# Seven products for eight in the feed-forward stage, and an early projection for the second embedding layer

## The diff under test

Feed-forward: the weight matrix, cut in 2 by 2 blocks of slabs, and the activations, cut in features and in halves of tokens, are multiplied by one level of Strassen's scheme in Winograd's form. GpSimd forms four sums of weight blocks per step, VectorE forms four differences of activation blocks and combines seven products, ScalarE copies the first product out of PSUM. A step is one pair of gate or up slabs (22 steps, each product 4 matmuls) or four down slabs (4 steps, each product 11 matmuls). The loops of the stage are unrolled. Second embedding layer: its projection has slabs of its own, is computed on TensorE at the end of the routing block, and is copied by ScalarE to SBUF, where it waits until embedding layer 1.

```diff
-Q_MOE = Q_OUT1 + KD
+Q_PP = Q_OUT1 + KD
+Q_MOE = Q_PP + 2
...
-        def out_block(q0, name, rhs, nxt):
+        def out_block(q0, name, rhs, nxt, count=RING):
...
-                    if nxt:
-                        prefetch(sp, q0 + KD, nxt)
+                    prefetch(sp, q0 + KD, nxt, count)
...
+        halves = (slice(0, HALF), slice(HALF, T))
+        PRODUCTS = ("P1", "P2", "P6", "P5", "P7", "P3", "P4")
+        sum_ready, diff_ready, sub_mm, p1_copied, sub_read = map(signal, (
+            "sum_ready", "diff_ready", "sub_mm", "p1_copied", "sub_read"))
+
+        def sub_psum(x, name):
+
+            n = (7 * x + PRODUCTS.index(name)) % 8
+            return ps[n // 2][:, 512 * (n % 2):512 * (n % 2) + HALF]
+
+        def sub_product(pe, x, name, lhs, kt, rhs):
+
+            for k in range(kt):
+                mm = pe.matmul(sub_psum(x, name), lhs[:, k * P:(k + 1) * P], rhs(k), start=k == 0, stop=k == kt - 1)
+            return mm
+
+        def weight_sums(pool, out, a11, a12, a21, a22):
+
+            ready = sum_ready.count
+            sum_ready.on(pool.tensor_tensor(out(0), a21, a22, ALU.add))
+            pool.wait_ge(sum_ready.sem, ready + 1)
+            sum_ready.on(pool.tensor_tensor(out(1), out(0), a11, ALU.subtract))
+            sum_ready.on(pool.tensor_tensor(out(2), a11, a21, ALU.subtract))
+            pool.wait_ge(sum_ready.sem, ready + 2)
+            sum_ready.on(pool.tensor_tensor(out(3), a12, out(1), ALU.subtract))
+
+        def token_diffs(dve, S, b11, b12, b21, b22, t1, t2, t3, signals):
+
+            S(dve.tensor_tensor(t1, b12, b11, ALU.subtract), signals[0])
+            S(dve.tensor_tensor(t2, b22, t1, ALU.subtract), signals[1])
+            S(dve.tensor_tensor(t3, b22, b12, ALU.subtract), signals[2])
+            S(dve.tensor_tensor(b12, b21, t2, ALU.subtract), signals[3])
+
         def ffn_block(gain):
...
+            PAIRS, KH, KU = KF // 2, KF // 2, KD // 2
+            NX = 2 * PAIRS
...
+            late = PRODUCTS[2:]
+            order = [(0, "P1"), (0, "P2"), (1, "P1"), (1, "P2")] + [(x, n) for x in (0, 1) for n in late] \
+                + [(x, n) for x in range(2, NX) for n in PRODUCTS]
...
+                @block.gpsimd
+                def _(pool):
+                    for x in range(NX):
+                        q = Q_GU + 2 * x
+                        wait_slab(pool, q)
+                        wait_slab(pool, q + 1)
+                        if x >= 2:
+                            pool.wait_ge(slab_used.sem, Q_GU + 2 * (x - 2) + 1)
+                        w1, w2 = slot(q), slot(q + 1)
+                        weight_sums(pool, lambda n: sums(x, n), w1[:, 0:512], w1[:, 512:D], w2[:, 0:512], w2[:, 512:D])
+                    for d in range(KU):
+                        q = Q_DN + 4 * d
+                        for n in range(4):
+                            wait_slab(pool, q + n)
+                        pool.wait_ge(slab_used.sem, q - 1 if d else q)
+                        weight_sums(pool, dsums, *[slot(q + n)[:, 0:SLAB] for n in range(4)])
...
+                    for x, name in order:
+                        q = Q_GU + 2 * x
+                        if name == "P1":
+                            wait_slab(pe, q)
+                            if x >= 2:
+                                pe.wait_ge(sub_read.sem, sub_read.at(7 * (x - 1)))
+                            for k in range(KU):
+                                if x == 0:
+                                    pe.wait_ge(u_ready.sem, u_ready.at(k + 1))
+                                mm = pe.matmul(sub_psum(x, name), slot(q)[:, k * P:(k + 1) * P], lo[:, k, halves[0]],
+                                               start=k == 0, stop=k == KU - 1)
+                            sub_mm.on(mm)
+                        elif name == "P2":
+                            if x:
+                                pe.wait_ge(p1_copied.sem, p1_copied.at(x))
+                            for k in range(KU):
+                                if x == 0:
+                                    pe.wait_ge(u_ready.sem, u_ready.at(KU + k + 1))
+                                mm = pe.matmul(sub_psum(x, name), slot(q)[:, 512 + k * P:512 + (k + 1) * P], hi[:, k, halves[0]],
+                                               start=k == 0, stop=k == KU - 1)
+                            sub_mm.on(mm)
+                        elif name == "P6":
+                            if x:
+                                pe.wait_ge(sub_read.sem, sub_read.at(7 * (x - 1) + READ["P2"]))
                             else:
-                                mm = product(pe, pt(2 * (m % 2) + s), slot(Q_GU + 2 * m + s), KD, lambda n: u3[:, n, :])
-                            mm.then_inc(slab_used.sem, 1)
-
-                    norm_pe(pe)
-                    hidden_tiles(pe, hidden)
-
-                    def down(m, turn):
-                        k = None if turn is None else (turn, 2 * DPER)
-                        if m < DPEEL:
-                            pe.wait_ge(hid_done.sem, hid_done.at(KF))
-                        if m >= 2:
-                            pe.wait_ge(evac.sem, evac.at(nth(m - 2, turn, DPER)))
-                        for s in range(2):
-                            wait_slab(pe, Q_DN + 2 * m + s, k)
-                            product(pe, pt(m), slot(Q_DN + 2 * m + s), KF // 2, lambda n: hid(s * (KF // 2) + n),
-                                    first=s == 0, last=s == 1).then_inc(slab_used.sem, 1)
-
-                    down_tiles(pe, down)
+                                pe.wait_ge(diff_ready.sem, diff_ready.at(2))
+                            pe.wait_ge(sum_ready.sem, sum_ready.at(4 * x + 2))
+                            sub_mm.on(sub_product(pe, x, name, sums(x, 1), KU, lambda k: tu[1][:, k]))
...
+                    for d in range(KU):
+                        q, x, s0 = Q_DN + 4 * d, NX + d, 4 * NX + 4 * d
...
+                        for k in range(KH):
+                            if d == 0:
+                                pe.wait_ge(hid_done.sem, hid_done.at(k + 1))
+                            mm = pe.matmul(sub_psum(x, "P1"), slot(q)[:, k * P:(k + 1) * P], hid(k)[:, halves[0]],
+                                           start=k == 0, stop=k == KH - 1)
+                        sub_mm.on(mm)
+                        wait_slab(pe, q + 1)
+                        pe.wait_ge(p1_copied.sem, p1_copied.at(x))
+                        sub_mm.on(sub_product(pe, x, "P2", slot(q + 1), KH, lambda k: hid(KH + k)[:, halves[0]]))
+                        pe.wait_ge(sub_read.sem, free("P2"))
+                        pe.wait_ge(sum_ready.sem, sum_ready.at(s0 + 2))
+                        sub_mm.on(sub_product(pe, x, "P6", dsums(1), KH, lambda k: tdn[1][:, k]))
...
+                    for x in range(NX):
+                        m = x // 2
+                        act.wait_ge(sub_mm.sem, sub_mm.at(nth[x, "P1"]))
+                        p1_copied.on(act.activation(p1(x), sub_psum(x, "P1"), ACT.Copy))
+                        if x % 2:
+                            for j, n, read in ((0, 0, 1), (1, 1, 5), (0, 1, 6), (1, 0, 7)):
+                                act.wait_ge(sub_read.sem, sub_read.at(7 * (x - 1) + read))
+                                silu_done.on(act.activation(gate(j, n), gate(j, n), ACT.Silu))
...
+                    dve.wait_ge(u_ready.sem, u_ready.at(2 * KD))
+                    lo, hi = u3[:, 0:KU], u3[:, KU:KD]
+                    token_diffs(dve, S, lo[:, :, halves[0]], lo[:, :, halves[1]], hi[:, :, halves[0]], hi[:, :, halves[1]],
+                                *tu, [diff_ready] * 4)
+                    for x in range(NX):
+                        m, q = x // 2, Q_GU + 2 * x
+                        dst = (lambda j, n: hid(m + KH * j)[:, halves[n]]) if x % 2 else gate
+                        of = lambda name: sub_psum(x, name)
+                        dve.wait_ge(p1_copied.sem, p1_copied.at(x + 1))
+                        dve.wait_ge(sub_mm.sem, sub_mm.at(nth[x, "P2"]))
+                        S(dve.tensor_tensor(dst(0, 0), of("P2"), p1(x), ALU.add), sub_read)
+                        dve.wait_ge(sub_mm.sem, sub_mm.at(nth[x, "P6"]))
+                        S(dve.tensor_tensor(p16(x), of("P6"), p1(x), ALU.add), sub_read)
+                        dve.wait_ge(sub_mm.sem, sub_mm.at(nth[x, "P5"]))
+                        S(dve.tensor_tensor(dst(0, 1), of("P5"), p16(x), ALU.add), sub_read)
+                        dve.wait_ge(sub_mm.sem, sub_mm.at(nth[x, "P7"]))
+                        S(dve.tensor_tensor(dst(1, 0), of("P7"), p16(x), ALU.add), sub_read)
+                        S(dve.tensor_tensor(dst(1, 1), of("P5"), dst(1, 0), ALU.add), sub_read)
+                        dve.wait_ge(slab_used.sem, q + 1)
+                        S(dve.tensor_tensor(dst(0, 1), of("P3"), dst(0, 1), ALU.add), sub_read)
+                        dve.wait_ge(slab_used.sem, q + 2)
```

(164 more changed lines are left out.)

39 lines of the change are left out of this document (22 added, 17 removed).

## What the kernel has to compute

```python
def swiglu(x, wg, wu, wd):                    # even layer: D_FF = 2816
    return (jax.nn.silu(x @ wg) * (x @ wu)) @ wd

def trunk(...):                              # layer i = 0: feed-forward, 1: top 2 of 8 experts
    h = h + swiglu(rmsnorm(h, norm_ffn[0]), ffn_w_gate[0], ffn_w_up[0], ffn_w_down[0])   # i = 0
    h = h + moe_swiglu(rmsnorm(h, norm_ffn[1]), ...)                                      # i = 1
    gate = jax.nn.sigmoid(rmsnorm(h, norm_ple[i]) @ w_ple_gate[i])
    h = h + gate * (p[i] @ w_ple_proj[i])     # p[i]: (tokens, 256)
```

## The kernel as it stood

| | |
|---|---|
| median of 3 runs | 2205.89 us (2204.86 to 2206.89) |
| the profiled execution | 2205.01 us, span 2203.1 us |
| granted clock of TensorE, mean | 0.933 |
| TensorE matmul busy | 1974.1 us (90%) |
| VectorE, ScalarE, GpSimd busy | 636.3, 317.3, 123.0 us |

### Its profile

How to read it: one execution, slowest core, us unless ns; L and a number is a source line. 1 busy time by engine, 2 the same in 40 slices (tenths; PEclk the granted TensorE clock), 3 DMA queues, 4 the chain that set the end, 5 groups by cost and what they waited for, 6 DMA issues and landing times. The chain is left out here.

```text
span 2203.1 us, 33272 instructions
## 1 busy us (share of the span) xinstructions
PE 1974.1 (90%) x14332; PEld 1741.5 (79%) x14332; DVE 636.3 (29%) x1109; ACT 317.3 (14%) x628; POOL 123.0 (6%) x142
## 2 busy tenths in 40 slices
PE   6988997789999999988999776949999999999686
PEld 5876993578888888876888454738999999999675
DVE  5378656330000000034520666141100111011133
ACT  2463222010000000012230111111000000000021
POOL 0000224100000000000000200010000000000100
PEclk9999999899999999999999766958999999999788
DMA  8211000112222222212222100027677678888510
GB/s 321 73 49 65 4 4 25 58 58 77 77 76 76 89 80 68 71 65 92 74 71 91 69 20 22 20 80 237 216 259 255 239 250 282 315 311 290 200 34 39
DMA packets 66066, 264.43 MB, mean 120 GB/s; under 512 B 7272, under 2 KB 8424, under 8 KB 64648
## 3 DMA queue, kind: packets, MB, share of 16 engines
q1 hardware_dynamic: 59092, 237.48, 30.9%
q0 software_dynamic: 4912, 18.50, 2.2%
q10 hardware_dynamic: 1924, 6.44, 0.9%
HBM read 237.41 MB, written 24.99 MB: 119 GB/s over the span
## 5 line engine op out<-in xcount | busy, mean ns | idle before, releaser
L192 PE MATMUL ps<-normed,ring 128*128 128x260 f32 x3264 | 723.1, 383 | 0.0
L192 PEld LDWEIGHTS ps<-normed,ring 128*128 128x128 f32 x3264 | 620.8, 190 | 97.7 <-issue 2.4
L2364 PE MATMUL ps<-proj,ring 128*128 128x128 f32 (+5 forms) x2816 | 351.9, 288 | 0.6 <-ACT proj L2312 0.6
L2364 PEld LDWEIGHTS ps<-proj,ring 128*128 128x128 f32 x2816 | 350.9, 192 | 0.9 <-issue 0.8
L2374 PE MATMUL ps<-wide,ring 128*128 128x128 f32 (+5 forms) x1408 | 184.3, 290 | 0.0
L2374 PEld LDWEIGHTS ps<-wide,ring 128*128 128x128 f32 x1408 | 179.9, 194 | 0.4
L192 PE MATMUL ps<-proj,ring 128*128 128x260 f32 x640 | 150.6, 396 | 19.3 <-PEq L1042 8.5
L192 PEld LDWEIGHTS ps<-proj,ring 128*128 128x128 f32 x640 | 126.3, 198 | 41.4 <-issue 14.0
L192 PE MATMUL ps<-wide,ring 128*128 128x260 f32 x704 | 154.6, 383 | 0.9 <-DVE wide L1344 0.9
L192 PEld LDWEIGHTS ps<-wide,ring 128*128 128x128 f32 x704 | 133.7, 190 | 21.8 <-DVE wide L1344 1.3
L2456 DVE TENSOR_TENSOR wide<-temps,ps 128x128 f32<-128x128 f32 (+5 forms) x88 | 26.7, 304 | 328.1 <-PE ps L2364 328.1
(11 more groups left out here) (462 smaller groups left out, 1835.4 us busy)
## 6 DMA issues: line engine op xcount, KB each, us to landing
ring<-in_w_moe_gu SPq DMA_DIRECT2D x176, 512.0 KB, 4.5
ring<-in_w_moe_dn SPq DMA_DIRECT2D x64, 704.0 KB, 5.9
ring<-in_w_gu SPq DMA_DIRECT2D x44, 512.0 KB, 3.2
ring<-in_w_in_cd SPq DMA_DIRECT2D x25, 512.0 KB, 3.2
ring<-in_w_in_ab SPq DMA_DIRECT2D x22, 512.0 KB, 3.3
ring<-in_w_dn SPq DMA_DIRECT2D x16, 704.0 KB, 4.0
ring<-in_w_ple SPq DMA_DIRECT2D x16, 640.0 KB, 4.0
slots_hbm<-wide POOLq DMA_DIRECT2D x1, 8704.0 KB, 29.0
```

The lines of the kernel that those rows point to most:

```text
L192: mm = pe.matmul(dst[0:width, a:a + HALF], slab[:, k * width:(k + 1) * width], x[:, a:a + HALF], start=first and k == 0, stop=last and k = ...
L2364: mm = pe.matmul(hid_psum(w, m, s), slot(q0 + 2 * m + s)[:, f * P:(f + 1) * P], XG(w, f), start=f == 0, stop=f == KD - 1)
```

## On the chip

Change in run time: -2.3%.

The changed kernel took 2156.7 us (median of 4 runs, 2152.89 to 2157.13) against 2206.39 us for the kernel before in the same job: ratio 0.9766, 95% interval 0.975 to 0.9783, or 49.7 us less. Forecast were 2140 us, 65.6 less. The profiled execution took 2156.36 us, span 2154.6 us, granted clock 0.930.

A forecast was written before the change was run, and what follows sets the result against it. The prediction took TensorE to bound the feed-forward stage. Its terms: 2205.9 - 57.6 (fewer matmuls) + 5 (start and down) - 13.5 (last embedding layer) + 0.5 (routing) = 2140.3 us; predicted 2140, range 2133 to 2150.

The forecast's parts named there:

- 132 fewer matmuls are worth 57.6 us: Feed-forward stage: seven products for eight drop 132 matmuls of 0.437 us from TensorE's path, minus 57.6 us.
- No steady wait, because the PSUM banks give a step of slack: Feed-forward steps of 12.2 us: GpSimd's 5 us and VectorE's 10.6 of 24.4 us hide, with nearly a step of slack.
- 4 us at the start: Feed-forward start: 2 us waiting for token differences, and GpSimd's sums may slow VectorE in the normalisation; 4 us charged.
- 1 us where down begins: Feed-forward stage, where the down matmuls begin: 1 us charged.
- 13.5 us in the last embedding layer, at most 1 us more in routing: Projections leave the last embedding layer, minus 13.5 us; in routing the scatter held the stage anyway, plus 0 to 1.
- The way to slower, GpSimd's sums at three times their length in every step,: Feed-forward: sums sharing SBUF with VectorE take 15.6 us per 12.2 us step, adding 74 us: 2214; slower had chance 0.02.

## Review

### Why the prediction fell short

The kernel became faster for the reasons forecast, but by 49.7 us and not by 65.6: 2156.7 us, above the range of 2133 to 2150. The step that failed is the charge for VectorE and GpSimd running side by side: 4 us at the start of the feed-forward stage (2 of them for the token differences) and 1 us where down begins. They cost about 6.4 and 13.3. The main cause is a wait: a VectorE operation with two inputs in SBUF lasted until the GpSimd sum running beside it was over, 3.23 us for 0.46, just where TensorE needed its result. Of the 15.9 us that are missing 13.1 lie in this stage and 1.3 in the last embedding layer; the rest is within what two profiles of one kernel differ by.

- *132 fewer matmuls are worth 57.6 us.* This held. In the steady part TensorE stayed busy all 60 of 60 us at full clock, 0.218 us per record as before. The stage became 39.5 us shorter; 57.6 less 6.4 and 13.3 gives 37.9, and nearly all of the rest is the 0.9 us that TensorE stood in the kernel before where down begins, and 0.5 us less between the last product and the next norm (2.33 us for 2.80).
- *No steady wait, because the PSUM banks give a step of slack.* This held, though not because VectorE's operations kept the 0.48 us that were counted. The multiplications, without the four where down begins, took 0.98 us in the mean, and VectorE was busy 30.7 of 60 us where the count gave 26; TensorE stood nowhere between the third product and the start of down.
- *4 us at the start.* The eight first normalisation operations took 8.35 us for 3.29, beside GpSimd's sums of 1.3 to 1.5 us. From the norm's matmul to the end of the first four products (32 records) it was 18.7 us, 5.4 more than before, with TensorE at its lower clock for longer, and the next product waited another 1.0. Starting the sums after the norm brought the 3.29 us back but made the sums and the token differences wait for each other, 3.5 us at the next product, which then ran at a granted clock of 0.65 at first. The stage became only 1.3 us shorter, and no gain in the kernel's time is shown.
- *1 us where down begins.* This is the main miss. The last steps of gate and up end with four multiplications on VectorE that read two tiles from SBUF, and down's first product needs what follows from them. Just then GpSimd began four sums of 3.2 us. Each multiplication lasted as long as one sum, 12.9 us together for 1.8 alone; TensorE stood 11.0 us and ran its next 24 records in 7.5 us where 24 at full clock take 5.2, since the granted clock was 0.50 for the first 4 us: 13.3 in all. With the sums held back until the differences were done the kernel took 2145.06 us, 11.6 less, the stage was shorter by the same 11.6, and the wait was gone (1.2 us came back at the third product). With the same sums cut in quarters the multiplications took 1.0 us each, the wait was 4.6 us, and the stage was 5.7 us shorter, although GpSimd's work took longer, 16.1 us for 13.1. So it is neither VectorE's chain by itself nor a sharing in proportion: an operation waits for one whole operation of the other engine. The prediction did say that the sums may slow VectorE at the start, but it had no row for how much, and it took the 1 us at down without a reason; what it worked out was whether the sums fit in a step (5 us of 12.2), and not what a sum does to a VectorE operation that TensorE is waiting for.
- The Trainium skill, "SBUF — State Buffer", section "Who interferes with whom", states that a VectorE instruction with two SBUF inputs contends with a GpSimd instruction that reads SBUF, and that one with at most one SBUF input, outside the two-port performance modes, does not. This trace agrees on both: 3.23 us for the multiplications beside the sums, and 0.43 us for the additions that take one input from PSUM, one of which (at 571.30 us) ran inside a sum from 570.96 to 572.23.
- *13.5 us in the last embedding layer, at most 1 us more in routing.* This nearly held: 12.2 less and 0.4 more (from the matmuls before the scatter to the next block's first load 21.4 us for 21.0). With the projection alone the kernel took 2192.7 us, 14.65 less than before in the same job. The two projections ahead of the first gate product were said to delay it by 3 us. Without them it started 4.2 us earlier, but TensorE came to it at a granted clock of 0.50 and took 9.7 us for 7.2, so its end came only 1.7 us earlier.
- The first mixer, which the change doesn't touch, ended 5.2 us later in the changed kernel's profile. A second profile of the unchanged kernel began its feed-forward stage at 473.3 us against 467.2 in the first, with a granted clock of 0.93 for 1.00 in a 50 us window of the mixer. This is a difference between executions, and what makes it is open. It puts a few microseconds into any comparison of two single profiles of this kernel.
- *The way to slower, GpSimd's sums at three times their length in every step,* did not come: they kept 1.27 to 1.46 us, and the hidden steps their 12.2 us. (Three times 1.26 us, four times a step, is 15.1 us and would have added 64 us, not 15.6 and 74.)

### What to carry to other kernels

Where work is moved to GpSimd, count not only whether it fits in the time of a step, but list the VectorE operations with two SBUF inputs that run beside it and charge each one a whole GpSimd operation. Then look at the edges of a stage, where no buffer hides that; holding GpSimd back there by one wait gained 11.6 us here, while at the start of the stage the same remedy only moved the wait. Where the overlap can't be avoided, shorter GpSimd operations shorten the wait: sums a quarter as long brought a multiplication from 3.23 to 1.01 us. An operand in PSUM avoided it in this kernel (0.43 us).

### What the runs showed of the hardware

The wait went in both directions: with the sums started after the norm, a sum of 512 columns on GpSimd took 2.1 to 2.3 us, for 1.27 alone, when it alternated with VectorE differences of 1040 columns, which themselves went from 1.24 to 2.2 us. A reciprocal on VectorE, which reads one input, took its usual 1.78 us beside the sums. Work taken from TensorE just before a product cost part of its gain in clock here: the last layer's first product, no longer preceded by projections, had a granted clock of 0.50 in its first 4 us (1.00 before) and took 2.6 us longer.
